# Input projection weights stored by blocks of 128 columns, one 4 KB run on each partition

### Which function is being tuned?

```python
D_MODEL = 1024
IN_COLS = 9216
h = rmsnorm(x, attn_norm_g[l])
proj = h @ w_in[l]                       # (1024, 9216)
hq, hf, hi, hg, aq, ak, av, gl = jnp.split(proj, IN_SPLITS, axis=-1)
y_hg = hgrn2_mix(hq, hf, hi, hg, lb_all[l], hg_out_norm_g[l]) @ w_branch_hg[l]
...
att = moba_attention(qh, kh, vh, rel_bias_table)
y_at = att.transpose(0, 2, 1, 3).reshape(B, S, AT_WIDTH) @ w_branch_attn[l]
gates = jax.nn.sigmoid(gl.reshape(B, S, N_BRANCH, D))
merged = gates[:, :, 0, :] * y_hg + gates[:, :, 1, :] * y_at
x = x + merged @ w_out[l]
h2 = rmsnorm(x, ffn_norm_g[l])
x = x + (jax.nn.silu(h2 @ w_ffn_gate[l]) * (h2 @ w_ffn_up[l])) @ w_ffn_down[l]
```

### What does the change do?

On the host the weight matrix is laid out anew: for each block of 128 columns, for each row p of 128, the eight rows k * 128 + p follow one another, 8 x 128 float32 = 4 KB. The view of the weights in device memory then gives one run of 4 KB for each partition, where it gave eight runs of 512 B. The tile on chip, the cast, the number and order of the loads and all that reads the tile stay as they were; the 72 loads that go through `w_cols` are concerned, other weights aren't.

```diff
-    w_in = din("w_in", [D, INC])
+    w_in = din("w_in", [INC, D])
...
-    w_in_v = w_in.rearrange("(kt p) c -> p kt c", p=128)
+
+    w_in_v = w_in.rearrange("(n p) (k c) -> n p k c", p=128, k=8)
...
     def w_cols(c0, h):
-        return w_in_v[:, :, c0 + h * 128:c0 + (h + 1) * 128]
+        return w_in_v[c0 // 128 + h]
...
-        "w_in": np.ascontiguousarray(np.asarray(inputs["w_in"], np.float32)[0]),
+        "w_in": np.ascontiguousarray(np.asarray(inputs["w_in"], np.float32)[0].reshape(8, 128, INC // 128, 128).transpose(
+            2, 1, 0, 3)).reshape(INC, D),
```

### Where does the old version spend its time?

How to read it: one execution, slowest core, us unless ns; L and a number is a source line. 1 busy time by engine, 2 the same in 40 slices (tenths; PEclk the granted TensorE clock), 3 DMA queues, 4 the chain that set the end, 5 groups by cost and what they waited for, 6 DMA issues and landing times.

```text
span 1963.9 us, 45426 instructions; the slowest of 8 cores (1951.8 to 1963.9 us)
## 1 busy us (share of the span) xinstructions
PE 1794.9 (91%) x15232; PEld 1135.1 (58%) x15232; DVE 1102.8 (56%) x2692; ACT 1035.8 (53%) x2012; POOL 466.3 (24%) x662
## 2 busy tenths in 40 slices
PE   3667898998998989998989988999999999999999
PEld 2445766767766767777667675444444444444444
DVE  2567967868768668678588684111245433443111
ACT  4777867878777778688687784111134111111000
POOL 3332322322322323223123223322231111110000
PEclk9889999999999999999999998999999999999999
DMA  9423503403412323034033126424296765430333
GB/s 214 119 65 45 80 2 59 66 7 69 51 20 67 40 36 77 13 59 66 2 69 56 14 72 96 43 24 42 22 218 181 98 77 60 43 33 10 109 107 107
DMA packets 199743, 129.67 MB, mean 66 GB/s; under 512 B 143872, under 2 KB 181856, under 8 KB 199520
## 3 DMA queue, kind: packets, MB, share of 16 engines
q0 software_dynamic: 143984, 42.48, 21.4%
q1 hardware_dynamic: 55536, 84.30, 14.9%
HBM read 152.19 MB, written 17.02 MB: 86 GB/s over the span
## 4 chain that ended last, share of the span: by engine, by line
PE 67%; DVE 10%; issue 7%; DMA 7%; ACT 5%; POOL 3%; DVEq 0%; SPq 0%; ACTq 0%; POOLq 0%
PE ps L1393 8%; PE ps L1398 8%; PE ps L1417 8%; PE ps L457 5%; PE ps L482 5%; PE ps L595 3%; PE ps L649 3%; PE ps L1216 3%; PE ps L1220 3%; DMA arena<-w_in 3%; PE ps L1229 3%; PE ps L1224 3%; PE ps L535 2%; PE ps L463 2%; DVE arena L883 2%
## 5 line engine op out<-in xcount | busy, mean ns | idle before, releaser
L725 ACT ACTIVATE arena<-ps 128x512 bf16<-128x512 f32 (+1 forms) x560 | 307.5, 590 | 68.3 <-PE ps L510 51.5
L535 PE MATMUL ps<-arena 128*128 128x129 bf16 x2240 | 219.6, 222 | 3.3 <-DVE arena L896 1.5
L883 DVE TENSOR_TENSOR arena<-arena 128x512 bf16<-128x512 bf16 x480 | 203.4, 446 | 23.5 <-DMA arena<-mask_d 17.0
L506 PE MATMUL ps<-arena 128*128 128x256 bf16 x576 | 156.4, 273 | 35.5 <-DVE attT L913 15.3
L1427 ACT ACTIVATE arena<-ps 128x512 f32<-128x512 f32 x88 | 52.4, 597 | 247.8 <-PE ps L1393 247.8
L535 PEld LDWEIGHTS ps<-arena 128*128 128x128 bf16 x2240 | 169.9, 99 | 22.9 <-issue 7.3
L1089 POOL TENSOR_SCALAR arena<-arena 128x128 bf16<-128x128 f32 x256 | 107.6, 437 | 292.4 <-DVE arena L976 249.0
L1393 PE MATMUL ps<-hT,arena 128*128 128x512 bf16 x704 | 167.7, 381 | 3.3 <-DVE ohgT L1438 3.3
L1398 PE MATMUL ps<-hT,arena 128*128 128x512 bf16 x704 | 166.6, 380 | 0.0
L1094 POOL TENSOR_TENSOR arena<-arena 128x512 f32<-128x512 f32 x64 | 96.1, 1502 | 237.5 <-DVE arena L995 237.5
L457 PE MATMUL ps<-hT,arena 128*128 128x512 bf16 x512 | 130.4, 402 | 21.3 <-ACT hT L707 11.7
(11 more groups left out here) (186 smaller groups left out, 3479.8 us busy)
## 6 DMA issues: line engine op xcount, KB each, us to landing
arena<-mask_d SPq DMA_DIRECT2D x240, 128.0 KB, 3.2
arena<-w_in POOLq DMA_DIRECT2D x72, 256.0 KB, 7.3
attT<-x_seq SPq DMA_DIRECT2D x16, 512.0 KB, 4.7
ohgT<-x_seq SPq DMA_DIRECT2D x16, 512.0 KB, 4.1
hT<-x_seq SPq DMA_DIRECT2D x16, 512.0 KB, 10.1
out<-hT SPq DMA_DIRECT2D x16, 512.0 KB, 8.5
hT<-out SPq DMA_DIRECT2D x32, 256.0 KB, 2.6
out<-hT SPq DMA_DIRECT2D x32, 256.0 KB, 2.1
```

What stands on the lines that cost most here:

```text
L506: pe.matmul(PS[bank][:, 0:256], ka, QT[:, q0:q0 + 256], start=True, stop=True)
L535: mm = pe.matmul(O[:, qi * 130:qi * 130 + 129], P[:, c:c + 128], Vaug[:, 2 * n + r_, 0:129], start=(n == 0 and r_ == 0 and qi == 0), stop= ...
L725: act.activation(out=PT[u % 6][:, 0:w], in_=PS[RB[("u", u)]][:, 0:w], func=AF.Exp).then_inc(S["a_exp"], 1)
L883: dve.tensor_tensor(out=P, in0=P, in1=mask_in[:, c % NCHUNK, i % 2, :].unsqueeze(1).broadcast_to([128, 2, 256]), op=ALU.mult).then_inc(S[" ...
```

### How long did it take before?

| what | value |
| --- | --- |
| time, median of 3 runs | 1964.16 us (1963.5 to 1965.34) |
| the profiled execution's own time | 1965.6 us |
| its span on the slowest core (core 7) | 1963.9 us |
| spans of all cores | 1951.8 to 1963.9 us |
| TensorE matmul busy | 1794.9 us, 91% |
| VectorE, ScalarE, GpSimd busy | 56%, 53%, 24% |
| DMA packets | 199743, of which 143872 under 512 B |
| chain that ended last | TensorE 67%, VectorE 10%, issue 7%, DMA 7% |

### Did it help?

Faster: a run takes 0.72% less time than it did.

The kernel takes 1951.27 us (median of 7 runs) against 1965.16 us of the kernel before, run beside it: the ratio is 0.9928 with a 95% interval of 0.991 to 0.9946, so 0.5 to 0.9% faster.

What follows compares the result with a forecast made beforehand. The prediction took the DMA engines to bound the start, and TensorE with its instruction order later. Its terms, 9.4 + 3 = 12.4 us, took about 12 us off 1964.2, giving 1952 us, range 1944 to 1959.

Steps and rivals of the forecast that it cites:

- One wait of 9.4 us: TensorE's wait for head 0's key weight, all later work queued behind it; claimed to come off the end almost whole.
- Few packets no longer stand in line behind those of x: At the crowded start, the six early weight loads' packets no longer queue behind x; longest landing before was 33.5 us.
- Runs eight times as long cost half of the DMA time: A weight load's 3.0 us of all engines is halved; six loads in the first 16 us free 9 us.
- Half of the other 6.0 us of waiting: TensorE's remaining waits for w_in loads; half counted as gain, 3 us, since other inputs arrive soon after.
- The issue on GpSimd: GpSimd's issuing of the weight loads; not counted as a gain.
- The other side: At the start, weight packets pass x tiles; first group and TensorE's clock rise come later; near 1968 us; slower 0.03.

### Why was the prediction right?

The main cause: in the kernel before, the seven weight loads of head 0 were split into 1024 small packets each and met the tiles of the input x, from SyncE's queue, on full DMA engines (share 0.97 to 1.00 over the first 50 us), so that TensorE, which takes its work in a fixed order, waited 7.4 to 10.9 us for the key weight and up to 3.7 us for the query weight of the recurrence. After the change it waits for none of them. With these seven of 72 loads alone in the new layout, the mean span of the eight cores fell by 12.9 us, with the 65 others alone by 2 us; the whole change brought 13.4 us.

**One wait of 9.4 us comes off almost whole, and the time is near 1952 us.** The time was 1951.27 us, and all cores were 9.8 to 11.8 us ahead by the end of head 0's projections. But the wait was read as one weight's, and that is only the first of a row. With the first two weights of head 0 (forget and key) alone in the new layout the key weight came in time, yet TensorE then stood 5.0 to 8.8 us before the query weight of the recurrence, and the mean span fell by 5.1 us; with the other five alone it fell by 4.0 us, where all seven gave 12.9. By the end of head 0's projections the two parts were ahead by 0.7 and 1.9 us, all seven by 10.5. The 9.4 us came off because all the loads behind it got better by the same change. A wait in a chain is worth its length only if what comes after it is ready earlier too.

**Few packets no longer stand in line behind those of x.** This is the mechanism, and a run in the old layout shows it: with the x tiles from the eighth on held back until the key weight was there, the 1024 packets of that weight landed 2.5 us after the weight ahead of them, where they took 12.8 us beside the x tiles on the same core (2.5 to 4.7 and 12.0 to 15.1 us on the eight cores). In the changed kernel, 128 packets beside the x tiles took 3.1 to 4.1 us. So many small packets without the tiles, or few packets beside them, are quick; only the two together are slow. The kernel with the tiles held back gained nothing as a whole (ratio 1.0011), since TensorE then waited 6.2 to 10.0 us for the query weight and 4.6 to 9.5 us for the gate weight of the recurrence. The packet counts show how: while both queues had work, they moved equally many packets, and not equally many bytes (in the kernel before 0.10 to 0.13 MB of weights beside 1.35 to 1.46 MB for each 5 us from 15 to 30 us, in 373 to 500 packets each), and without x tiles queue 0 moved 1866 to 2170 packets in 5 us. In the kernel after, from 25 to 30 us, the counts are again near each other, 241 to 300 of queue 0 and 248 to 296 of queue 1, at most 38 apart on a core, but they carry 0.45 to 0.55 MB of weights. Beside the x tiles a load of 1024 packets lost 8.8 to 11.9 us on the eight cores, against the run with the tiles held back.

**Runs eight times as long cost half of the DMA time, so the start is freed of 9 us.** Too large, and no part of the predicted sum; the half was the author's estimate. The queue of the weights, queue 0, went from 21.5% to 17.6% of sixteen engines' time, in the mean of the eight cores and of spans of 1957.5 and 1944.1 us: 421 to 342 us, so an estimate of 1.1 us less for each of the 72 loads, somewhat over a third of the 3.0 us that each took by the prediction, not half, and 6.6 us for six loads. The DMA share of the first 50 us was 0.86 to 0.93 on the eight cores after the change and 0.97 to 1.00 before, while the engines moved 241 to 243 GB/s instead of 210 to 216. Freed engines by themselves were not what counted: with the five later loads of head 0 alone in the new layout the key weight landed as late as before, at 34 to 38 us.

**Half of the other 6.0 us of waiting, 3 us.** The size is about right, in part by luck: beyond the 9.4 us the mean span fell by 4.0 us more, but that half of these waits would count was not worked out, and the runs don't show where the 4.0 us come from. Part is the query weight in head 0; the 65 loads of the later heads and of the merge stage alone gave 2 us. With only head 0's loads changed the lead also grew, from 10.5 us at the end of head 0's projections to 12.7 us at the end of the kernel, so some is gained later without a change there; why wasn't found out.

**The issue on GpSimd isn't a gain.** Right, though it did get shorter, 0.55 us for 0.89 us, and GpSimd's busy time fell from 466.3 to 443.6 us. With 65 of the 72 loads in the new layout, and their issues shorter, the mean span fell by only 2 us.

**The other side: longer weight packets delay the x tiles and the first group.** The prediction gave this way 1968 us, with the first group as much later as the key weight comes earlier. The delay is real and small: in the mean of the eight cores two groups of x tiles land after 4.9 and 5.0 us, before after 4.4 and 4.2, and the first group of projections begins at 24.8 us, 1.1 us later than before (3.2 us at most, on two cores not later at all), while the key weight lands 20.6 us earlier, at 14.7 us after 35.3. So the key projection begins 8.3 us earlier and not 9.4. TensorE's granted clock over the first 50 us, 0.97 of its full level in the mean of the eight cores, is the same before and after. The matmuls do become quicker at the start: the transposes of x (line 444, now 445) took 311 to 314 ns in the median over the first 24 us on every core of both kernels, and 219 ns between 44 and 50 us on seven cores of the kernel before. But that came no later after the change: the first eight matmuls of the key projection took 2.23 to 3.58 us, where the same eight, 8.3 us later in the mean, had taken 3.35 to 3.57. Where only forget and key weight were changed, the first group began 2.5 us later.

### What carries over to other kernels?

At a crowded start, count the packets of each load and not only its bytes: a weight of many short runs that shared the DMA engines with tiles of long rows arrived late here, and laying it out on the host with one long run for each partition gained just there. A wait on a load is worth its length only if the loads behind it arrive earlier too; change the whole row of them, since two of the seven here gave 5.1 us, five 4.0 and all 12.9. Loads that have a whole stage of time to land gained little: 65 of 72 gave 2 us. And a row of one core is best set beside a row of the same core, or means beside means, since cores of one execution differ: the share of SyncE's queue after the change is 14.3 to 16.4% by the core.

### What did the runs show of the hardware that was not expected?

GpSimd took 873 to 1033 ns to issue a load from w_in of 1024 runs, and 535 to 708 ns to issue one of 128 runs, over all 72 loads and eight cores. First the key weight of head 0 in the kernel before (core 7: 1024 runs), then in the kernel after (core 2: 128 runs); ns least, median and most, start in us:

```profile
L1130 POOL DMA_DIRECT2D arena<-w_in x1: 892/892/892, 2.6 to 2.6; - x1
```

```profile
L1131 POOL DMA_DIRECT2D arena<-w_in x1: 553/553/553, 2.3 to 2.3; - x1
```

That is 0.34 us less for 896 runs fewer; with 128 runs 0.55 us are left. Fewer packets on one queue didn't make the other queue's loads faster: the mask loads, on SyncE's queue, landed after 3.0 to 3.2 us on the eight cores before and 3.1 to 3.7 us after, and that queue's share of engine time was 14.6% before and 14.9% after in the mean of the eight cores, with the same 55536 packets.
